# Fetching each 4 MB expert-weight unit as two transfers of 2 MB with two credits

## The diff under test

Every full unit becomes two transfers of 2 MB, on the first and the second 16 KB of each partition. TensorE counts half units (`half_used`), after every second of the four slices of a gate-up unit and after every fourth of the eight slices of a down unit. Each transfer waits for the count of the half that it overwrites. `early_units` with its own pieces is gone, and its two units are fetched in halves like all others. TensorE still waits for both halves before it begins a unit. The pieces of the last three units and their waits stay where they were. Counts that other engines wait for are doubled.

```diff
-            return base_units(r, t) + (n + 1 if n < 4 else n if n < 9 else FRONT_UNITS + n - 3)
+        def credit(r, t, n, half):
+            if n <= EXTRA:
+                return base_units(r, t) + (2 + 2 * n if n < EXTRA else FRONT_HALVES)
+            return base_units(r, t) + FRONT_HALVES + 1 + half + 2 * (n - 5 if n < 9 else n - 4)
...
             def stream(r, t, n):
-                sync.wait_ge(s.unit_used, credit(r, t, n))
-                sync.dma_start(slot(n), source(t, n)).then_inc(landed[place(n)], 16)
-
-            def early_units(r):
-                for i in range(4):
-                    if i < 3:
-                        sync.wait_ge(s.first_used, 4 * r + (i + 1))
-                    else:
-                        sync.wait_ge(s.unit_used, credit(r, 0, 5))
-                    o = slice(HALF * i, HALF * i + HALF)
-                    sync.dma_start(slot(5)[:, o], source(0, 5)[:, o]).then_inc(landed[place(5)], 16)
-                ...
+                for half in range(2):
+                    sync.wait_ge(s.half_used, credit(r, t, n, half))
+                    o = slice(UNIT // 2 * half, UNIT // 2 * (half + 1))
+                    sync.dma_start(slot(n)[:, o], source(t, n)[:, o]).then_inc(landed[place(n)], 16)

             def all_units(r):
-                early_units(r)
-                for n in range(7, 9):
+                for n in range(5, 9):
                     stream(r, 0, n)
...
             def gate_up(r, t, p, e, k, last_pair=False):
-                if k % 4 == 3:
-                    last.then_inc(s.unit_used, 1)
-                elif p == 0 and e == 0 and k in (0, 1, 2, 5):
-                    last.then_inc(s.first_used, 1)
+                if k % 2 == 1:
+                    last.then_inc(s.half_used, 1)
...
             def down(p, e, kf, last_pair=False):
-                if kf == NK - 1:
-                    last.then_inc(s.unit_used, 1)
+                if kf % 4 == 3:
+                    last.then_inc(s.half_used, 1)
```

More of the change, by code:

```diff
@@ L53 @@
 FRONT_LOADS = 11
-FRONT_UNITS = 4
+FRONT_HALVES = 8
 PAIR_UNITS = 6
@@ L104, in __init__ @@
         self.front_used = sem("front_used")
-        self.unit_used = sem("unit_used")
-        self.first_used = sem("first_used")
+        self.half_used = sem("half_used")
         self.sq_x = sem("sq_x")
@@ L414, in base_units @@
         def base_units(r, t):
-            return r * ROUND_UNITS + t * (TURN * PAIR_UNITS)
-        def credit(r, t, n):
-            return base_units(r, t) + (n + 1 if n < 4 else n if n < 9 else FRONT_UNITS + n - 3)
+            return r * (2 * ROUND_UNITS) + t * (2 * TURN * PAIR_UNITS)
+        def credit(r, t, n, half):
+            if n <= EXTRA:
+                return base_units(r, t) + (2 + 2 * n if n < EXTRA else FRONT_HALVES)
+            return base_units(r, t) + FRONT_HALVES + 1 + half + 2 * (n - 5 if n < 9 else n - 4)
         def number(r, t, p):
@@ L495, in all_units @@
                     n = PAIR_UNITS + u
-                    sync.wait_ge(s.unit_used, credit(r, LOOPS, n))
+                    sync.wait_ge(s.half_used, credit(r, LOOPS, n, 1))
                     for i, (k0, k1) in enumerate(PIECES[u]):
@@ L516, in _ @@
                 with sync.Fori(1, ROUNDS) as r:
-                    sync.wait_ge(s.unit_used, r * ROUND_UNITS)
+                    sync.wait_ge(s.half_used, r * (2 * ROUND_UNITS))
                     sync.dma_start(at(ring, 3 * UNIT, UNIT), w_dn[0, :, :]).then_inc(landed[3], 16)
@@ L760, in y_out @@
                 def y_out(i):
-                    act.wait_ge(s.unit_used, FRONT_UNITS + base_units(r, t) + PAIR_UNITS * p + 5 + i)
+                    act.wait_ge(s.half_used, FRONT_HALVES + base_units(r, t) + 2 * (PAIR_UNITS * p + 5 + i))
                     bank = (Y_LAST if last else Y_BANK)[i]
@@ L1137, in experts @@
                 T = number(r, t, p)
-                used = FRONT_UNITS + base_units(r, t) + PAIR_UNITS * p
+                used = FRONT_HALVES + base_units(r, t) + 2 * PAIR_UNITS * p
                 def y_out(i):
-                    dve.wait_ge(s.unit_used, used + 5 + i)
+                    dve.wait_ge(s.half_used, used + 2 * (5 + i))
                     bank = (Y_LAST if last else Y_BANK)[i]
@@ L1144, in experts @@
                 for i in range(2):
-                    dve.wait_ge(s.unit_used, used + 2 * (i + 1))
+                    dve.wait_ge(s.half_used, used + 4 * (i + 1))
                     TS(gsb, ps[:, 2 + 2 * i, :], LIMIT, None, ALU.min).then_inc(s.g_ready, 1)
@@ L1357, in _ @@
                                   toep[:, :, 8 * q + g, :], start=(g % 4 == 0), stop=False, skip_group_check=True)
-            last.then_inc(s.unit_used, FRONT_UNITS)
+            last.then_inc(s.half_used, FRONT_HALVES)
             pe.wait_ge(s.raw_pool, 1)
@@ L1469, in _, with arrived @@
             pe.wait_ge(s.bdn_ready, 1)
-            def arrived(r, t, n):
+            def arrived(r, t, n, last_piece_=False):
                 m = n if n < 4 else n - 1
                 if n == EXTRA:
-                    pe.wait_ge(landed[EXTRA], r * 16 + 16)
+                    pe.wait_ge(landed[EXTRA], r * 32 + 32)
                 else:
-                    cut = {0: 48, 1: 16}.get(place(n), 0) if n > 4 else 0
-                    pe.wait_ge(landed[place(n)], r * (RING_TURNS * 16 + {0: 48, 1: 16}.get(place(n), 0))
-                               + t * (PAIR_UNITS // 2 * 16) + ((m // RING + 1) * 16 + cut))
+                    pe.wait_ge(landed[place(n)], r * (RING_TURNS * 32 - 16) + t * (PAIR_UNITS // 2 * 32)
+                               + ((m // RING + 1) * 32 - (16 if last_piece_ else 0)))
             def last_arrived(r, u, k):
@@ L1486, in last_arrived @@
                     elif k == k0:
-                        arrived(r, LOOPS, PAIR_UNITS + u)
+                        arrived(r, LOOPS, PAIR_UNITS + u, True)
             def gather(r, t, p):
@@ L1630, in _ @@
                 with pe.Fori(1, ROUNDS) as r:
-                    pe.wait_ge(landed[3], r * (16 * RING_TURNS))
+                    pe.wait_ge(landed[3], r * (32 * RING_TURNS - 16))
                     idle = at(ring, 3 * UNIT, P)
-                    mm(ps[:, 4, 0:P], idle, idle, start=True, stop=True).then_inc(s.unit_used, 1)
+                    mm(ps[:, 4, 0:P], idle, idle, start=True, stop=True).then_inc(s.half_used, 2)
                     pe.wait_ge(s.sc_added, r * (4 * PAIRS) + 1)
```

## What the kernel has to compute

```python
def reference(x, ..., router_w, router_b, w_gu, b_gu, w_dn, b_dn, final_norm):
    ...                                       # the mixers: x = x + mixed @ w_out
    h = rmsnorm(x, norm_ffn)
    logits = h @ router_w + router_b          # (256, 32)
    top_vals, top_idx = lax.top_k(logits, 4)
    gates = softmax(top_vals)
    # for each expert e, on the rows that chose it:
    gu = xb @ w_gu[e] + b_gu[e]               # (rows, 1024) @ (1024, 2048)
    gate = minimum(gu[:, :1024], 7.0)
    up = clip(gu[:, 1024:], -7.0, 7.0)
    act = gate * sigmoid(1.702 * gate) * (up + 1.0)
    y = act @ w_dn[e] + b_dn[e]               # (rows, 1024) @ (1024, 1024)
    # weighted by the gates and added back to the tokens
    return rmsnorm(x + moe, final_norm)
```

## Baseline

| | |
|---|---|
| median of the runs | 1048.54 us |
| the profiled execution: its time / its span | 1050.09 us / 1048.3 us |
| TensorE matmul busy | 985.5 us (94%) |
| VectorE, ScalarE busy | 273.7 us (26%), 120.8 us (12%) |
| bytes moved, mean rate | 421.33 MB, 402 GB/s |
| weight units in transfers of 4 MB | 62 of gate-up, 29 of down |
| time from issue to landing, median | 29.8 us and 26.8 us |
| chain that ended last | PE 64%, DMA 30%, DVE 4% |

### Its profile

How to read it: one execution, slowest core, us unless ns; L and a number is a source line. 1 busy time by engine, 2 the same in 40 slices (tenths; PEclk the granted TensorE clock), 3 DMA queues, 4 the chain that set the end, 5 groups by cost and what they waited for, 6 DMA issues and landing times.

```text
span 1048.3 us, 12955 instructions
## 1 busy us (share of the span) xinstructions
PE 985.5 (94%) x5484; PEld 408.9 (39%) x5484; DVE 273.7 (26%) x587; ACT 120.8 (12%) x211; POOL 47.2 (4%) x36
## 2 busy tenths in 40 slices
PE   8999999999999989899999999999999999898997
PEld 6876534343334333242424333332424243332432
DVE  6884413122222221221312222112213122112212
ACT  3334300000000000100000000000000000001002
POOL 1960000000000000000000000000000000000000
PEclk9999999999999999999999999999999999999999
DMA  9539887999999999999999999999999999999994
GB/s 346 210 129 435 344 359 322 380 438 422 437 433 429 436 425 438 429 431 435 426 438 426 435 434 428 438 424 438 429 433 435 426 438 429 431 434 428 438 414 178
DMA packets 22524, 421.33 MB, mean 402 GB/s; under 512 B 2592, under 2 KB 2720, under 8 KB 8672
## 3 DMA queue, kind: packets, MB, share of 16 engines
q1 hardware_dynamic: 20912, 417.60, 93.5%
q10 hardware_dynamic: 1280, 1.77, 0.6%
q0 software_dynamic: 304, 1.57, 0.4%
HBM read 418.70 MB, written 1.05 MB: 400 GB/s over the span
## 4 chain that ended last, share of the span: by engine, by line
PE 64%; DMA 30%; DVE 4%; ACT 1%; issue 1%; SPq 0%; DVEq 0%; ACTq 0%
PE ps L1529 22%; PE ps L1510 22%; DMA ring<-w_gu 17%; DMA ring<-w_dn 13%; PE ps L1495 6%; PE ps L1614 3%; PE ps L1276 2%; PE ps L1264 2%; PE ps L1523 1%; PE ps L1571 1%; PE ps L1544 1%; DMA xn<-x_t 1%; DVE arena L1143 1%; PE ps L1409 1%; PE ps L1301 0%
## 5 line engine op out<-in xcount | busy, mean ns | idle before, releaser
L1510 PE MATMUL ps<-ring,arena 128*64 128x512 f32 x2048 | 460.2, 605 | 25.8 <-DMA ring<-w_gu 25.7
L1510 PEld LDWEIGHTS ps<-ring,arena 128*64 128x64 f32 x2048 | 145.2, 139 | 319.6 <-issue 287.0
L1529 PE MATMUL ps<-ring,arena 128*64 128x512 f32 x1024 | 230.0, 596 | 8.3 <-DMA ring<-w_dn 8.3
L1146 DVE TENSOR_SCALAR arena<-ps 128x512 f32<-128x512 f32 x32 | 22.1, 691 | 463.7 <-PE ps L1510 463.7
L1529 PEld LDWEIGHTS ps<-ring,arena 128*64 128x64 f32 x1024 | 70.6, 137 | 144.3 <-issue 134.2
L1614 PE MATMUL ps<-arena 128*128 128x512 f32 x128 | 59.1, 605 | 13.8 <-DVE arena L1143 13.8
L1143 DVE COPY arena<-ps 64x512 f32<-64x512 f32 x32 | 22.2, 694 | 190.3 <-PE ps L1529 190.3
L1495 PEld LDWEIGHTS ps<-arena,xn 128*128 128x128 f32 x512 | 58.4, 192 | 13.4 <-issue 13.4
L1495 PE MATMUL ps<-arena,xn 128*128 128x128 f32 x512 | 61.4, 278 | 0.9 <-DVE arena L1175 0.9
L1164 DVE TENSOR_TENSOR acc<-ps,acc 128x512 f32<-128x512 f32 x60 | 41.5, 692 | 26.8 <-PE ps L1614 26.8
L1614 PEld LDWEIGHTS ps<-arena 128*128 128x128 f32 x128 | 23.0, 189 | 50.8 <-issue 47.5
(11 more groups left out here) (255 smaller groups left out, 447.6 us busy)
## 6 DMA issues: line engine op xcount, KB each, us to landing
ring<-w_gu SPq DMA_DIRECT2D x62, 4096.0 KB, 29.8
ring<-w_dn SPq DMA_DIRECT2D x29, 4096.0 KB, 26.8
ring<-w_dn SPq DMA_DIRECT2D x9, 1024.0 KB, 22.8
ring<-w_in SPq DMA_DIRECT2D x5, 1024.0 KB, 16.2
ring<-w_out SPq DMA_DIRECT2D x4, 1024.0 KB, 17.7
ring<-w_gu SPq DMA_DIRECT2D x2, 2048.0 KB, 11.4
ring<-w_gu SPq DMA_DIRECT2D x4, 1024.0 KB, 25.6
ring<-w_dn SPq DMA_DIRECT2D x1, 2048.0 KB, 22.3
```

Source lines behind the costliest of these rows:

```text
L1146: TS(gsb, ps[:, 2 + 2 * i, :], LIMIT, None, ALU.min).then_inc(s.g_ready, 1)
L1510: last = mm(ps[64 * h:64 * h + 64, 2 + 2 * e + b, :], xtg[:, k, 64 * e:64 * e + 64], r3(slot(n), 4)[:, k % 4, FE * b + 512 * h:FE * b + 51 ...
L1529: last = mm(ps[64 * h:64 * h + 64, (Y_LAST if last_pair else Y_BANK)[e], :], act_t[e][:, (kf % 4) * P + (kf // 4) * 64:(kf % 4) * P + (kf ...
```

## Timing with the edit

Run time stayed within half a per cent, up by 0.24%.

| | before | after |
|---|---|---|
| median of 10 runs each | 1049.31 us | 1051.76 us |
| ratio, 95% interval | | 1.0024 (1.0015 to 1.0034) |
| the profiled execution's span | 1048.3 us | 1049.0 us |
| 4 MB transfers / 2 MB transfers of weights | 91 / 3 | 0 / 187 |

The change makes the kernel slower by 2.5 us, between 1.6 and 3.6 us by the interval. The kernel before was measured again beside the experiments and took 1048.62 and 1048.88 us there, so differences of some tenths between medians of different rounds are not firm.

What follows compares the result with a forecast made beforehand. The prediction took the weight stream on the DMA engines, never idle from about 205 us, as the bound. 1048.5 us less 3.5 us for early credits plus 9 us for further transfers gave 1054 us, range 1045 to 1059 us.

Steps and rivals of the forecast that it cites:

- the stream's rate and its stops set the end: From about 205 us the DMA engines never idle; the end follows the stream's rate and its idle time before that.
- the early credits give 3.5 us: At the stop near 175 us, a credit at the down unit's middle comes 3.5 us earlier; the next stop moves equally.
- the coarser pieces of the first two units cost nothing in the end: At the start, coarser pieces cost under 2 us, which the stop at 175 us absorbs.
- a fixed cost of some 0.12 us for each transfer: From unit 9 to the last wait, one more transfer in each of 80 units costs 9.6 us, taken as 9 us.
- The predicted sum: Whole kernel: 1048.5 us less 3.5 us for early credits plus 9 us for further transfers, giving 1054 us.
- The 425 GB/s for 2 MB pieces: Streaming speed estimated as 446/1.05 from one 10 us window where two 2 MB transfers run, against 430 with 4 MB.
- the 415 GB/s for 1 MB pieces: Streaming speed estimated as 411/0.99 in the tail, mostly 1 MB pieces, against 430 with 4 MB transfers.
- The rival that 2 MB transfers stream as fast as 4 MB: In the stream, only the earlier start is left: 1045 us; no own chance, faster by over 0.2% had 0.22.

## Afterwards

### Why the prediction was right in direction and too large in size

The main cause of the outcome is that a 4 MB unit cut in two consists of 16 KB packets instead of 32 KB packets, and the stream of weights, which never pauses from about 205 us to the last wait near 960 us and sets the end, runs at 428 GB/s instead of 432. That costs 6.1 us: with every unit in two transfers but each transfer waiting for the whole unit before it, the kernel took 1054.74 us against 1048.62 us. The earlier credits give 3.4 us of it back. The sum is +2.7 us, the measured change +2.45 us (1051.76 against 1049.31 us). Below, a pair is two experts, six units of 4 MB.

- **That the stream's rate and its stops set the end: right.** The DMA engines are busy throughout from 205 us. With only the two units at the stops fetched in halves, a pair takes as long as before (58.28 us), the stream gets past the stops earlier, and the end came 2.5 us earlier.
- **That the early credits give 3.5 us, all at the two stops near 175 and 190 us, and nothing later: right in where, and 3.5 us is the upper edge of what was measured.** With two transfers for each unit but a credit for the whole unit, the last wait of the chain lands 3.4 us later than in the changed kernel, 958.47 against 955.11 us, while a pair takes 58.73 us in both, so nothing is gained later. With only the two units at the stops fetched in halves, the kernel before falls from 1048.62 to 1046.16 us; that is -2.5 us, with an interval of -3.7 to -1.6 us. The 1 us between 2.5 and 3.5 is not explained beyond 0.15 us for the two further cuts.
- **That the coarser pieces of the first two units cost nothing in the end: borne out, within a few tenths.** A kernel that keeps the 1 MB pieces there and fetches later units in single transfers of 16 KB rows took 6.1 us more than the kernel before. One with the halves of the change there, and later units in two transfers without early credits, took 6.1 us more too, and in both the last wait ends 828.6 us after the first gate-up matmul.
- **The step that failed is the cost, in its size and in its name.** The prediction took "a fixed cost of some 0.12 us for each transfer" from three windows of the kernel before and, a little rounded down, made 9 us of it. It is 0.077 us for each cut of a 4 MB unit: (58.73 - 58.27)/6 from the pairs, 80 x 0.077 = 6.2 us for the 80 units from the first stop to the last wait, and 6.1 us measured with the early credits taken out. The predicted sum was +5.5 us where +2.45 us came; nearly all of the difference is this term, 9 us where 6.1 us came. And it is not the transfer that costs: with one transfer for each unit, but rows of 16 KB, a pair takes 58.72 us and the kernel 6.1 us more, just as with two transfers.
- **Why it was read too large.** The 425 GB/s for 2 MB pieces was one window of 10 us divided by a share printed to two decimals (446/1.05), and the 415 GB/s for 1 MB pieces one window of 30 us in the tail (411/0.99). With 1 MB pieces throughout, the stream runs at 422 GB/s over 760 us, and the same window of the tail, with the same pieces, moves 418 GB/s in the kernel after. A window of 10 or 30 us does not settle a difference of one per cent.
- **The rival that 2 MB transfers stream as fast as 4 MB, which gave 1045 us**, did not come: 760 us at 428 GB/s against 432 exclude it. Its time for the early start alone is close to what the kernel with two split units showed, 1046.16 us.

An estimate for one DMA engine, if the packets are spread evenly over the 16: a further cut of each unit of a pair is 6 x 128/16 = 48 more data packets, so 0.46 us/48 = 9.6 ns for each. With units in quarters, where a pair takes 59.66 us, 1.39 us more than before, it is 144 more, and 1.39 us/144 = 9.7 ns. Whether that is the packet itself or the jump in HBM address that comes with each, these runs do not show.

### What to carry to other kernels

Where a transfer stream is the bound, judge a split by the time that each further packet adds (here, as estimated, some 10 ns on each engine, 0.8% of the stream's time when 32 KB rows become 16 KB rows) and set it against what the finer credits give. The finer credits pay only where the stream really stops for want of a buffer. Here, behind the units that the kernel before already fetched in pieces, that is near 175 and 190 us and never again. So split the transfers at the stops and leave the others whole: that kernel took 1046.16 us against 1048.62 us, where the split everywhere lost 2.5 us. Read a rate difference of 1% from the period of a repeating stage over many repetitions, not from a window of 10 us.

### What the runs showed of the hardware that was not expected

- The completion packets of a further transfer cost next to nothing in a queue that is always full: 58.73 us for a pair with twelve transfers, 58.72 us with six of the same packet size and the same number of data packets.
- Cutting a 4 MB transfer by partitions, 64 rows of 32 KB in each half, halves the stream: 211 instead of 432 GB/s with all 16 DMA engines busy, a pair takes 119.3 us, the kernel 1902.91 us. The Trainium skill, page "SBUF — State Buffer", section "Door 1: The DMA port swizzle", says that partitions 0 to 63 reach only the 8 even ports of 16 and partitions 64 to 127 the 8 odd ones; by that rule half the rate is what such a transfer gets, and the trace agrees. The two halves of a unit, one behind the other on one queue, did not make up for each other. Cutting along the free dimension costs 0.8%.
- In that kernel TensorE, waiting for weights almost half of the time (429.56 us busy of 760 us), was granted a mean clock of 0.76 between 205 and 965 us, a mix of its two levels of 2.4 and 1.2 GHz, against 0.99, nearly always 2.4 GHz, in the kernel before. The clock was low behind waits: the 16 matmuls of a down unit begun at 224.30 us, behind a wait of 8.93 us, took 5.18 us, and the next 16, begun at 230.00 us, 3.65 us. The stream was the bound there either way, with a DMA share of 1.00.
